# A count read at the routing, engines that branch each for itself, and another order of the fillers in two layer heads

**Profiler page.** One profiled execution on the slowest core, in us unless ns is written; L12 is line 12 of the kernel. 1 busy time (PEld: TensorE's weight loads), 2 busy tenths in 40 slices (PEclk: granted clock), 3 DMA queues, 4 the chain that ended last, 5 costly groups with the idle time before them and its releaser, 6 DMA issues. The chain is left out here.

```text
span 2482.7 us, 33149 instructions
## 1 busy us (share of the span) xinstructions
PE 2326.2 (94%) x13436; PEld 2028.7 (82%) x13437; DVE 1776.1 (72%) x2221; ACT 1333.1 (54%) x1457; POOL 0.2 (0%) x5
## 2 busy tenths in 40 slices
PE   5979999988999999999999999898799999979998
PEld 5868999977888888888888888687599988759997
DVE  2345556775898989898989899645488863548885
ACT  3343334544776777777777777535443343544333
POOL 0000000000000000000000000000000000000000
PEclk9989999998999999999999999889799999979999
DMA  5323554323999989898989899534045442414551
GB/s 189 147 94 114 186 188 156 122 85 145 344 366 338 379 330 380 329 379 329 378 332 378 332 373 364 228 129 153 32 164 191 174 171 95 153 39 161 187 183 73
DMA packets 78816, 551.80 MB, mean 222 GB/s; under 512 B 9834, under 2 KB 10632, under 8 KB 12484
## 3 DMA queue, kind: packets, MB, share of 16 engines
q1 hardware_dynamic: 76062, 541.32, 58.1%
q10 hardware_dynamic: 2598, 8.30, 1.0%
HBM read 548.54 MB, written 1.05 MB: 221 GB/s over the span
## 5 line engine op out<-in xcount | busy, mean ns | idle before, releaser
L131 DVE TENSOR_TENSOR weights_low<-weight_ring,weights_high 128x2048 fp32r<-128x2048 f32 x500 | 1143.2, 2290 | 312.1 <-ACT weights_high L121 301.3
L121 ACT CAST weights_high<-weight_ring 128x2048 fp32r<-128x2048 f32 x500 | 953.3, 1908 | 141.2 <-PE banks L149 128.3
L147 PE MATMUL banks<-weights_high,hidden_columns_high 128*128 128x512 f32 (+1 forms) x1560 | 574.8, 368 | 16.4 <-DVE hidden_columns L452 4.3
L149 PE MATMUL banks<-weights_high,hidden_columns_low 128*128 128x512 f32 (+1 forms) x1560 | 560.1, 359 | 0.0
L148 PE MATMUL banks<-weights_low,hidden_columns_high 128*128 128x512 f32 (+1 forms) x1560 | 559.4, 359 | 0.0
L147 PE MATMUL banks<-hidden_columns_high,weights_high 128*128 128x256 f32 x1280 | 365.8, 286 | 10.5 <-DVE statistics L564 8.6
L148 PE MATMUL banks<-hidden_columns_low,weights_high 128*128 128x256 f32 x1280 | 364.7, 285 | 0.0
L149 PE MATMUL banks<-hidden_columns_high,weights_low 128*128 128x256 f32 x1280 | 364.7, 285 | 0.0
L147 PEld LDWEIGHTS banks<-weights_high,hidden_columns_high 128*128 128x128 f32 x1560 | 305.9, 196 | 58.0 <-issue 11.0
L149 PEld LDWEIGHTS banks<-weights_high,hidden_columns_low 128*128 128x128 f32 x1560 | 304.8, 195 | 40.8
L148 PEld LDWEIGHTS banks<-weights_low,hidden_columns_high 128*128 128x128 f32 x1560 | 305.9, 196 | 36.0
(11 more groups left out here) (386 smaller groups left out, 1944.6 us busy)
## 6 DMA issues: line engine op xcount, KB each, us to landing
weight_ring<-in_moe_ff SPq DMA_DIRECT2D x336, 1024.0 KB, 5.5
weight_ring<-in_conv_ff SPq DMA_DIRECT2D x66, 1024.0 KB, 4.9
weight_ring<-in_dense_ff SPq DMA_DIRECT2D x33, 1024.0 KB, 4.8
weight_ring<-in_w_in SPq DMA_DIRECT2D x18, 1024.0 KB, 4.8
weight_ring<-in_b_w_in SPq DMA_DIRECT2D x13, 1024.0 KB, 4.8
weight_ring<-in_a_w_in SPq DMA_DIRECT2D x10, 1024.0 KB, 6.7
weight_ring<-in_cmp_w SPq DMA_DIRECT2D x8, 1024.0 KB, 4.8
weight_ring<-in_w_o SPq DMA_DIRECT2D x8, 1024.0 KB, 6.6
```

The costliest lines, as they stand in the source:

```text
L121: act.copy(self.high[:, s % PARTS, :], self.raw[:, c % RAWS, :]).then_inc(self.high_made.sem, self.high_made.one())
L131: vec.tensor_tensor(self.low[:, s % PARTS, :], self.raw[:, c % RAWS, :], f32(self.high[:, s % PARTS, :]), ALU.subtract).then_inc(self.low_ ...
L147: pe.matmul(to, lh, rh, start=first, stop=False)
L149: return pe.matmul(to, ll, rh, start=False, stop=last)
```

**Timings so far.**

| what | value |
| --- | --- |
| median of 3 runs | 2479.73 us (2478.67 to 2482.89) |
| profiled execution | 2484.02 us, its span 2482.7 us |
| TensorE busy | 2326.2 us (94%) |
| VectorE busy | 1776.1 us (72%) |
| ScalarE busy | 1333.1 us (54%) |
| mean granted TensorE clock | 0.961 of full speed |

**Reference program.**

```python
def moe_swiglu(h, w_router, w_gate_up, w_down):
    top_val, top_idx = lax.top_k(logits, TOP_K)
    ...
    for e in range(N_EXPERTS):
        gt, up = jnp.split(t @ w_gate_up[e], 2, axis=-1)
        y = (jax.nn.silu(gt) * up) @ w_down[e]
        out = out + combine[:, e:e + 1].astype(t.dtype) * y
...
def layer_norm(x, gain, bias):
    ...
    y = (xf - mu) * lax.rsqrt(var + NORM_EPS) * gain.astype(jnp.float32) + bias.astype(jnp.float32)
...
def spatial_gating(u, v, ln_g, ln_b, w_s, b_s):
    u = jax.nn.gelu(u)
    v = layer_norm(jax.nn.gelu(v), ln_g, ln_b)
    ...
    mixed = jnp.einsum('gts,bcsgd->bctgd', ws, vc) + b_s.T[None, None, :, :, None]
    return u * mixed.reshape(B, S, MLP_WIDTH)
...
def second_block(...):
        ...
        attn = nsa_attention(q, kc, vc, k_sel, kv(zvs), k_win, kv(zvw), gates)
        mlp = spatial_gating(zu, zv, gmlp_ln_g[i], gmlp_ln_b[i], gmlp_ws[i], gmlp_bs[i])
        mix = jnp.concatenate([rms_norm_2(attn, attn_out_g[i]), rms_norm_2(mlp, mlp_out_g[i])], axis=-1) @ w_o[i]
```

**Modification.** Three things. The count is read into registers of every engine right after the routing, and each engine tests its own register behind the experts, with barriers only inside the branch; a load of the square root table is added to the final norm. In the heads, the weight pieces of the gating unit's second half come before those of the compression, both are multiplied in steps 0 and 1, the gelu, the norm and the mixing product move to steps 2 to 10, and the first output product moves into steps 14 and 15. And two of the three inverse roots of a head are computed on VectorE, by a starting value from the bits and three Newton steps, in place of ScalarE's square root with a reciprocal.

```diff
--- before.py
+++ after.py
@@ -351,9 +351,9 @@
         in_w[layer] = W.plan([of_layer("w_in", layer, c, 9) for c in range(5)])
-        rest_w[layer] = [W.plan([of_layer("w_in", layer, 7, 9)])]
+        rest_w[layer] = [W.plan([of_layer("w_in", layer, c, 9)]) for c in (7, 8)]
         cmp_w[layer] = W.plan([of_layer("cmp_w1", layer, c, 4) for c in range(4)], split=False)
-        rest_w[layer] += [W.plan([of_layer("w_in", layer, c, 9)]) for c in (8, 5, 6)]
+        rest_w[layer] += [W.plan([of_layer("w_in", layer, c, 9)]) for c in (5, 6)]
         out_w[layer] = W.plan([of_layer("w_o", layer, c, 4) for c in (2, 3, 0, 1)])
@@ -1608,6 +1608,8 @@
+        begin()
+
         def mine(k):
@@ -1694,7 +1696,6 @@
         steps = NE * pairs
-        begin()
@@ -1737,11 +1738,13 @@
-        def tensor():
+        def first_tensor():
             banks_free()
...
                 gather_tensor(0, b)
+
+        def tensor():
             turn_pick_tensor(0)
@@ -1806,7 +1809,6 @@
         def vector():
-            pick_vector(0)
             for b in range(2):
@@ -1842,6 +1844,11 @@
+        pick_vector(0)
+        first_tensor()
+        for eng in (act, pe, pool, sp):
+            earlier(eng, step)
+        most = nc.values_load(COUNT[0:1, NE:NE + 1], min_val=0, max_val=S)
         tensor()
@@ -1958,8 +1965,8 @@
-        nc.all_engine_barrier()
-        with nc.If(nc.values_load(COUNT[0:1, NE:NE + 1], min_val=0, max_val=S) > CAP):
+        with nc.If(most > CAP):
+            nc.all_engine_barrier()
             with nc.Fori(0, NE) as e:
@@ -1980,6 +1987,8 @@
         def scalar():
+            earlier(act, step_a)
+            act.activation(idle, idle, ACT.Sqrt).then_inc(step_a.sem, step_a.one())
             earlier(act, x_done)
@@ -1987,7 +1996,8 @@
         def vector():
-            earlier(vec, gain_in, x_done, step_a)
+            earlier(vec, gain_in, x_done)
+            vec.wait_ge(step_a.sem, step_a.n)
             chained(vec.tensor_tensor_reduce(XN[:, 1, :], X[:, 1, :], X[:, 1, :], 1.0, 0.0, ALU.mult, ALU.add, ssq[:, 1:2]))
@@ -2073,7 +2083,7 @@
             for n in range(5):
-                W.scalar_high(min(first + n + 2, first + 5))
+                W.scalar_high(min(first + n + 2, first + 6))
                 act.wait_ge(W.used.sem, W.used_at[first + n])
@@ -2115,6 +2125,7 @@
             W.vector_low(first + 5)
+            W.vector_low(first + 6)
@@ -2130,7 +2141,7 @@
         top16, tot16 = stat(TT * NH2), stat(TT * NH2)
-        variance = mv2.rearrange("p (t k) -> p t k", t=TT)[:, :, 1]
+        variance = stat(TT)
         kvc = KVC.rearrange("p (k g d) -> p k g d", k=2, g=GROUPS)
@@ -2207,7 +2218,7 @@
         def hidden_turn_tensor():
-            pe.wait_ge(step_a.sem, step_a.at(1))
+            pe.wait_ge(step_a.sem, step_a.at(2))
             for i in range(4):
@@ -2259,7 +2270,7 @@
-            pe.wait_ge(spaced.sem, spaced.at(TT + 1))
+            pe.wait_ge(spaced.sem, spaced.at(TT))
             pe.wait_ge(evac.sem, evac.at(3))
@@ -2287,9 +2298,9 @@
             wh, wl = (x.rearrange("p (k n) -> p k n", k=2) for x in (wh, wl))
-            if t == 0:
+            if t == (n == 0):
                 pe.wait_ge(W.low_made.sem, value)
-                pe.wait_ge(hid_low.sem, hid_low.at(n + 1))
+                pe.wait_ge(hid_low.sem, hid_low.at(max(n + 1, 2)))
             cut = slice(t * P, (t + 1) * P)
@@ -2299,7 +2310,7 @@
                     made.append((t, h, mixed.sem, mixed.n))
-            if t:
+            if t != (n == 0):
                 W.release(c, last)
@@ -2312,12 +2323,16 @@
                     turn_p_tensor(s - 1)
-                if s in (0, 1, 6, 7, 8, 9, 10, 11):
-                    n = (0, 1, 6, 7, 8, 9, 10, 11).index(s)
-                    gating_tensor(n // 2, n % 2)
+                if s < 2:
+                    gating_tensor(s, 0)
+                    gating_tensor(s, 1)
+                if 6 <= s < 10:
+                    gating_tensor(2 + (s - 6) // 2, s % 2)
                 if 2 <= s < 6:
                     compress_tensor(s - 2)
-                if s == 16:
+                if s == 14:
+                    out_tensor(0, 1)
+                if s == 15:
                     pe.wait_ge(gated.sem, gated.at(4))
@@ -2330,14 +2345,12 @@
                     compressed_scores_tensor()
-                if s == 11:
+                    mix_tensor()
+                if s == 12:
                     compressed_p_tensor()
-                if s == 12:
+                if s == 13:
                     compressed_values_tensor()
-                    mix_tensor()
-                if s == 14:
                     half_turn_tensor(1, 6, 2)
-            out_tensor(0, 1)
             for t in range(TT):
@@ -2365,7 +2378,7 @@
         def hidden_scalar():
-            act.wait_ge(spaced.sem, spaced.at(1))
+            act.wait_ge(spaced.sem, spaced.at(TT + 1))
             act.activation(HID, HID, ACT.Gelu_apprx_tanh).then_inc(step_a.sem, step_a.one())
@@ -2405,35 +2418,28 @@
                     copy_p_scalar(s - 1)
-                if s in (2, 8, 10, 12):
-                    gating_copy_scalar((2, 8, 10, 12).index(s))
+                if s in (1, 2, 8, 10):
+                    gating_copy_scalar((1, 2, 8, 10).index(s))
+                if s in (2, 10):
+                    gelu_scalar((2, 10).index(s))
                 if s == 6:
...
                     hidden_copy_scalar()
-                if s in (4, 5, 7):
-                    W.scalar_high(gate_w[(4, 5, 7).index(s) + 1])
-                if s == 9:
-                    gelu_scalar(0)
-                if s == 10:
+                if s in (5, 7):
+                    W.scalar_high(gate_w[(5, 7).index(s) + 2])
+                if s == 11:
                     compressed_exp_scalar()
-                if s in (8, 10, 14):
-                    W.scalar_high(out_w[layer] + (8, 10, 14).index(s))
-                if s == 11:
-                    root_scalar(1, variance)
-                if s == 12:
+                if s in (9, 12, 14):
+                    W.scalar_high(out_w[layer] + (9, 12, 14).index(s))
+                if s == 13:
                     compressed_copy_scalar()
-                if s == 13:
-                    gelu_scalar(1)
-                if s == 14:
-                    root_scalar(2, ssq)
-                if s == 15:
                     half_high_scalar(1, 6)
...
             act.activation(XN[:, 0, 0:512], MX[:, 0, 0:512], ACT.Square, accum_out=ssq_a[:, 0:1]).then_inc(squared.sem, squared.one())
-            root_scalar(3, ssq_a)
+            root_scalar(1, ssq_a)
             W.scalar_high(out_w[layer] + 3)
@@ -2542,44 +2548,55 @@
+        def inverse_root_vector(x):
+
+            bits, y, z = STI[:, 8:10].bitcast(I32), STI[:, 10:12], stat(TT)
+            chained(vec.tensor_scalar(bits, x.bitcast(I32), 1, None, ALU.arith_shift_right))
+            chained(vec.tensor_scalar(y.bitcast(I32), bits, -1, 0x5f3759df, ALU.mult, ALU.add))
+            y = y.bitcast(F32)
+            for k in range(3):
+                chained(vec.scalar_tensor_tensor(z, y, -0.5, y, ALU.mult, ALU.mult))
+                chained(vec.tensor_tensor(z, z, x, ALU.mult))
+                chained(vec.scalar_tensor_tensor(y if k < 2 else x, z, 1.5, y, ALU.add, ALU.mult))
+
         def gating_norm_vector():
-            vec.wait_ge(step_a.sem, step_a.at(2))
+            vec.wait_ge(step_a.sem, step_a.at(1))
             for t in range(TT):
...
             chained(last)
-            vec.tensor_scalar(variance, variance, EPS, None, ALU.add).then_inc(averaged.sem, averaged.one())
+            chained(vec.tensor_scalar(variance, mv2.rearrange("p (t k) -> p t k", t=TT)[:, :, 1], EPS, None, ALU.add))
+            inverse_root_vector(variance)
         def gating_rows_vector(t):
-            if t == 0:
-                vec.wait_ge(rooted.sem, rooted.at(1))
-                chained(vec.reciprocal(variance, variance))
-            chained(vec.tensor_scalar(VV[:, t, :], VV[:, t, :], mv2[:, 2 * t:2 * t + 1], mv2[:, 2 * t + 1:2 * t + 2],
+            chained(vec.tensor_scalar(VV[:, t, :], VV[:, t, :], mv2[:, 2 * t:2 * t + 1], variance[:, t:t + 1],
                                       ALU.subtract, ALU.mult))
...
-        def gating_vector(t):
+        def gating_bias_vector():
+
             vec.wait_ge(mixed.sem, mixed.at(1))
-            if t == 0:
-                vec.wait_ge(step_a.sem, step_a.at(3))
-            mine = VV[:, t, :]
-            vec.tensor_tensor(mine.rearrange("p (g d) -> p g d", g=8), mixed_rows[:, :, t, :], spread(bs, HD), ALU.add).then_inc(
-                gated.sem, gated.one())
+            for t in range(TT):
+                last = vec.tensor_tensor(VV[:, t, :].rearrange("p (g d) -> p g d", g=8), mixed_rows[:, :, t, :], spread(bs, HD), ALU.add)
+            chained(last)
+
+        def gating_vector():
+            vec.wait_ge(step_a.sem, step_a.at(3))
+            for t in range(TT):
```

(51 more changed lines are left out.)

**Outcome.** Faster: a run takes 1.5% less time than it did.

| what | before | after |
| --- | --- | --- |
| median | 2479.98 us (2478.67 to 2482.89, 4 runs) | 2442.64 us (2437.57 to 2446.68, 4 runs) |
| profiled execution | 2484.02 us, span 2482.7 us | 2442.18 us, span 2440.9 us |
| TensorE busy | 2326.2 us | 2312.1 us |
| VectorE busy, instructions | 1776.1 us, 2221 | 1781.1 us, 2261 |
| ScalarE busy | 1333.1 us | 1321.5 us |

The ratio is 0.9845, 95% interval 0.9828 to 0.9863: the change takes off 37 us by the medians. The profiled executions differ by 41.8 us, since the one of before lay 4 us above its own median; what follows splits these 41.8 us.

The account below looks back on a forecast made before the run. In each layer's head TensorE was taken as the bound only while it has filler; later VectorE and ScalarE set the pace. Savings of 4 + 2 x 10 = 24 us gave likeliest 2456 us, range 2446 to 2470 us.

Parts of the forecast that it names:

- the two places: The end of the experts, booked at 4 us less, and each layer's head, booked at 10 us less a layer.
- sum of 24 us: Whole kernel: 4 us at the end of the experts plus 2 x 10 us for the layers, likeliest 2456 us.
- The end of the experts: Barrier, count load and branch: VectorE's 5.05 us gap shrinks to perhaps 1.5 us, a 1.28 us table load; 4 us booked.
- The moved gating halves: Two halves of 24 half-width matmuls, 5.5 us, cost in full in a head's first two steps and are missing later.
- Net of 10 us for a layer: Each layer's head: 10 us less, 8 of idle time and 2 of clock.
- The clock: Each layer's head: 2 us less; TensorE was granted 0.50 to 0.58 from 1758.20 to 1782.10 us.
- The roots on VectorE: Each root costs 11 chained operations, 4.4 us a layer, mostly under TensorE's products; both roots and four table loads leave the stretch.
- The first output product in the idle steps: In the late head stretch, TensorE busy 8.62 of 20.57 us, the first output product is put in; no separate size.
- The way to slower: VectorE's norm at step 3 and emptied steps 10 to 13 delay attention weights: 5 us lost a layer, 2486 us; slower 0.04.

**Why the prediction was right in direction and too small.**

The forecast was 2456 us with a range from 2446 to 2470 us; measured were 2442.6 us, below that range. It named the two places and the sign rightly. Its sum of 24 us met 37 us by the medians, 41.8 us between the traces. A step, below, is one of the 16 attention steps of a head.

**The main cause of the measured outcome** is the new order of the fillers in the two heads: with it (the roots on VectorE included) and without the change at the experts the kernel took 2453.8 us beside 2483.0 us. Steps 10 to 14 of a head fell from 44.7 and 45.1 us to 31.9 and 32.4 us, because work that stood one piece behind the other in the dependent chain left them: in step 10 the high and low parts of an output weight piece (1.80 us of ScalarE, then 2.29 us of VectorE), in step 11 a gating half of 24 matmuls (5.1 us, at TensorE's lower clock), in step 12 the mixing product (1.8 us), in step 14 another high part with the root's table load behind it (1.80 and 1.28 us). The second gelu and its gating, which were in step 13, took the place of the half in step 11, and half of an output product came into step 14. With all of the change but the early second gelu (of the half of the gating unit that is not normed), its gating and turning, and the early output product, a layer's projections and head took 176.8 and 178.0 us in place of 187.9 and 188.0 us; the full change reaches 170.6 and 172.0 us. Which step became shorter is measured; how the first 10 to 11 us split between the pieces named is read from the chains of waits and was not run piece by piece.

**The end of the experts, forecast 4 us.** The two traces show 6.2 us up to the next norm's first product, and this part alone gave 5 us (2477.7 us beside 2483.0 us). The barrier and the load of the count were read rightly. The terms that the forecast names give 4.8 us (5.05 us of gap less 1.5 us for a branch, and 1.28 us of table load), of which it booked 4. The 1.5 us were set aside for a branch of VectorE's own; VectorE's gap shrank to 0.13 us, but TensorE stands 1.52 us at that place without a wait that the profile shows, and its filler behind that now ends last. The forecast also counted one table load in the chain, and there were two, 1.28 us each: after the branch ScalarE loaded a table for the square and then another for the root. The Trainium skill, "ScalarE activation tables: per-element evaluation and per-set limits", section "Table sets in the compiler and the runtime", says that table loads are placed block by block; the trace agrees: with a root on an idle cell ahead of the square in the same block, the square loads nothing.

**The moved gating halves, forecast to cost 5.5 us at the front.** They cost 5.4 us in steps 0 and 1 of the first layer and 5.5 us in the second. This term was right.

**Net of 10 us for a layer, 8 of them idle time: the step that failed.** Measured were 17.3 and 16.0 us up to the end of the head and 1.5 us more in the late projection. The forecast gave no sum for the net. It said that the moved halves "are missing later, where VectorE and ScalarE set the pace", and so let them come back as little. That holds for the half of step 10, which ran beside the weight parts of ScalarE and VectorE. It fails for step 11, where the half stood in the chain with its whole 5.1 us. And the forecast put three things that leave the chain at nothing: the 4.1 us of weight parts in step 10 (the step went from 7.4 to 3.7 us), the mixing product of 1.8 us in step 12, and the high part of 1.80 us ahead of the root in step 14. It had looked for the gain in steps 13 and 14, around the gelu: with that gelu, its gating and its turning put back there, a layer's projections and head lost only 2.4 to 2.8 us.

**The clock, forecast 2 us a layer.** TensorE's busy time at the same 13436 matmuls fell by 14.1 us, of which 6.4 and 4.4 us lie in projections and heads, 1.5 us in each late projection. The Trainium skill, "TensorE: Matmul & The Clock Gate", section "Why this matters for your kernels", says that idle gaps between bursts of matmuls bring the clock back to its lower level; the traces agree: before, the stretch behind the 8.06 us wait of TensorE in step 14 had 0.50 granted. In the changed kernel the 4.99 us wait of step 11 is followed by 0.50 as well, through step 12 and most of step 13 (1734.80 to 1745.70 us), but steps 14 and 15, behind waits of at most 1.9 us, have 1.00. Beside 27.7 us of idle time that went, 14.1 us of busy time went too, about half as much again.

**The roots on VectorE, forecast 4.4 us of VectorE's time a layer, for four table loads out of the late stretch.** The size of a root was right (2.13 us, 11 operations). But who computes the roots carries nothing in the new order: with both on ScalarE again the kernel took 2444.6 us. In the old order the roots alone gave 0.9987 of the time before. The forecast let both roots leave the late stretch of steps 13 and 14; only the second stood there, with a table load of 1.28 us in the chain, and the first stood in step 11, outside the chain.

**The first output product in the idle steps.** Putting it behind again cost 3.5 and 3.6 us a head, 1.9 and 2.0 us of it clock. This mechanism was right, and it is the smaller part.

**The way to slower**, that emptied steps 10 to 13 would hold back the weights, went the other way: emptied steps became as short as 3.7 us (step 10, before 7.4 us).

**What to carry to other kernels.**

A filler in a step of a dependent chain is free only where its engine would wait anyway for longer than the filler takes. So price each filler by its own step: there, which engine's filler runs beside the chain, and which one stands in it? Here a gating half of TensorE was free in step 10 and cost its whole 5.1 us in step 11, and the parts of one weight piece, made by two engines one behind the other, cost 4.1 us in step 10. Look for the gain by timing each step of the chain before and after, not by the stretch with the lowest busy share: the emptiest stretch here (8.6 us busy of 20.6 us, steps 13 and 14) gave 5.2 us in the first layer, out of 12.8 us in steps 10 to 14 and 8.3 us behind them. Where TensorE falls to its lower clock, price its work there at the lower clock, and expect that idle time removed also brings back clock.

**What the runs showed that was not expected.**

The late projection of the first of the two layers, the same code in all eight kernels, takes 35.7 us in four of them and 34.2 us in the other four; its work does not change, only the stretch at the lower clock inside it. The same code behind the second layer takes 36.4 us in four kernels and 34.9 us in four, and these are not the same four: the kernel with only the heads changed has the short form first and the long one second (34.2 and 36.4 us), the one with only the roots changed the long form first and the short one second (35.7 and 34.9 us). Such a difference of 1.5 us hangs on what came earlier and can be taken for an effect of an edit.

A switch of ScalarE's table cost no more than its load. The Trainium skill, "ScalarE: Activation LUTs", section "What ACT_TABLE_LOAD costs", adds a drain of about 1380 ns to the load of about 1283 ns. Timeline of ScalarE in the changed kernel, copy, load, gelu, load, exponential:

```profile
1725.45 0.58 ACT L2377 COPY arena<-banks 128x512 f32<-128x512 f32 x1
1726.05 1.28 ACT L2388 ACT_TABLE_LOAD   x1
1727.34 1.06 ACT L2388 ACTIVATE arena<-arena 128x1024 f32<-128x1024 f32 x1
1728.41 1.28 ACT L2364 ACT_TABLE_LOAD   x1
1729.71 0.40 ACT L2364 ACTIVATE normalised_rows<-normalised_rows,statistics 128x128 f32<-128x128 f32 x1
```

The load starts 0.02 us after the copy ends and the gelu 0.01 us after the load: here the measurement decides, and it is 1.28 us a switch.

A taken branch over the whole skipped body of the experts cost VectorE nothing that shows beyond the 0.13 us between its two instructions. TensorE stands 1.52 us there; whether that is the branch was not run.
